# Gated delta rule of a two-block model: 64-token chunks with both directions on the partition halves, in place of 128-token tiles and a preparation stage

## The diff under test

The preparation stage is gone, and with it the DRAM tensors qk and gs. `gdn_loop` is rewritten: it takes chunks of 64 tokens, with the forward chunk on partitions 0 to 63 and the chunk of the reversed direction on 64 to 127, and all eight heads in one step, in two groups of four. It computes the gates once at the start, for all chunks, and the norms of q and k within the loop: squares on ScalarE, sums on VectorE, the power and the scaling of k on GpSimd. Each of the 19 rounds of the program holds parts of several steps: loads and norms for chunk i + 2, transposes, decays and products of keys for i + 1, the inverse of i (its matrix I - M; five multiplications, of which the powers' transposes are made by matmuls too), and values, output and state of i - 1. Matmuls for the two directions stand next to each other in the program. The rounds are written out, not a hardware loop. Four PSUM banks go round among 19 results a round.

```diff
-def gdn_prep(nc, c2, dab, a_log, dt_bias, half, qk, gs):
...
-def gdn_loop(nc, ident, qk, c2, gs, tri, out):
...
+DC = 64
+NCH = S // DC
+def gdn_loop(nc, ident, c2, dab, a_log, dt_bias, tri, half, out):
+    R, Z, rounds = range(NCH), range(2), range(-2, NCH + 1)
+    HG = DH // 2
+    W, NB, U = HG * P, 4, DH * DC
+    order = [("KS", 0), ("KS", 1), ("Tk", 0), ("Tk", 1), ("Tq", 0), ("Tq", 1), ("z", 0), ("z", 1), ("E", 0),
+             ("qS", 0), ("qS", 1), ("KK", 0), ("QK", 0), ("Az", 0), ("Az", 1), ("Sf", 0), ("Sb", 0), ("Sf", 1), ("Sb", 1)]
+    ahead = {"Tk": 1, "Tq": 1, "E": 1, "KK": 1, "QK": 1}
+    ring = {}
+    for i in rounds:
+        for kind, g in order:
+            j = i + ahead.get(kind, -1)
+            if j in R:
+                ring[kind, g, j] = len(ring)
...
+        r_, z_, t1 = ([st.sb(f"{n}{g}", [P, W]) for g in Z] for n in ("r", "z", "t1"))
+        S_, Sd = ([st.sb(f"{n}{d}", [P, DH * P]) for d in Z] for n in ("S", "Sd"))
+        pmp = [st.ps(f"pm{g}", [P, 2, HG * DC]) for g in Z]
+        xp = [st.ps(f"x{g}", [P, BANK]) for g in Z]
+        bank = [st.ps(f"b{b}", [P, BANK]) for b in range(NB)]
...
+        def filled(engine, kind, g, j):
+            m = ring[kind, g, j]
+            engine.wait_ge(full[m % NB], m // NB + 1)
+            return bank[m % NB], (free[m % NB], 1)
+        def taken(engine, kind, g, j):
+            m = ring[kind, g, j]
+            engine.wait_ge(free[m % NB], m // NB + 1)
...
+                for i in rounds:
...
+                        gp.tensor_tensor(heads(rr[:], DC), row8(u[:]), col(gam[:, jp, :], DC), ALU.mult).then_inc(rr_ok, 1)
+                    if js in R:
...
+                        for g in Z:
+                            for d in Z:
+                                if js:
+                                    taken(gp, ("Sf", "Sb")[d], g, js - 1)
+                                c = slice(g * W, (g + 1) * W)
+                                gp.tensor_tensor(heads(Sd[d][:, c], P), heads(S_[d][:, c], P), col(de[d][:, js, g * HG:(g + 1) * HG], P), ALU.mult).then_inc(sd_ok, 1)
+                    if i in R:
...
+                        gp.tensor_tensor(heads(kl[i % 2][:], P), heads(kn[i % 2][:], P), col(tl[:, i, :], P), ALU.mult).then_inc(kl_ok, 1)
+                    if jp in R:
...
+                        gp.tensor_tensor(heads(e2[:], DC), heads(e2[:], DC), col(beta[:, jp, :], DC), ALU.mult).then_inc(eb_ok, 1)
+                        gp.wait_ge(eb_ok, jp + 1)
+                        gp.tensor_tensor(heads(e2s[:], DC), heads(e2[:], DC), row8(ms[:]), ALU.mult).then_inc(es_ok, 1)
+                        if jp:
+                            taken(gp, "QK", 0, jp - 1)
+                        gp.tensor_tensor(heads(e2i[:], DC), heads(e2[:], DC), row8(u[:]), ALU.mult).then_inc(es_ok, 1)
+                        taken(gp, "KK", 0, jp)
+                        gp.tensor_tensor(heads(x0[jp % 2][:], DC), heads(mt0[jp % 2][:], DC), row8(idq[:]), ALU.add).then_inc(x0_ok, 1)
+                    if jn in R:
+                        gp.wait_ge(eps_ok, jn + 1)
+                        gp.tensor_tensor(ss[:, jn, :], ss[:, jn, :], half.to_broadcast([P, 2 * DH]), ALU.pow).then_inc(pow_ok, 1)
+                        gp.wait_ge(pow_ok, jn + 1)
...
+                        gp.tensor_tensor(heads(kn[jn % 2][:], P), heads(k[jn % 2][:], P), col(ss[:, jn, 0:DH], P), ALU.mult).then_inc(kn_ok, 1)
...
+                def begin(kind, g, j):
+                    m = ring[kind, g, j]
+                    if m >= NB:
+                        te.wait_ge(free[m % NB], m // NB)
+                    return bank[m % NB], (full[m % NB], 1)
+                def turned(kind, g, j, src):
+                    o, done = begin(kind, g, j)
+                    for h in range(HG):
+                        tr = te.transpose(o[:, h * P:(h + 1) * P], src[:, (g * HG + h) * P:(g * HG + h + 1) * P], ident)
+                    tr.then_inc(*done)
+                def keyed(kind, j, right):
+                    o, done = begin(kind, 0, j)
+                    for g in Z:
+                        for h in range(HG):
+                            c = slice((g * HG + h) * DC, (g * HG + h + 1) * DC)
+                            for d in Z:
+                                mm = te.matmul(o[lane[d], c], kt[g][j % 3][:, h, lane[d]], right[g][j % 3][:, h, lane[d]], start=True, stop=True)
+                    mm.then_inc(*done)
+                def on_state(kind, g, j, left):
+                    o, done = begin(kind, g, j)
+                    for h in range(HG):
+                        for d in Z:
+                            mm = te.matmul(o[lane[d], h * P:(h + 1) * P], left[g][j % 3][:, h, lane[d]],
+                                           S_[d][:, (g * HG + h) * P:(g * HG + h + 1) * P], start=True, stop=True)
+                    mm.then_inc(*done)
+                def small(kind, g, j, left, first, right):
+                    o, done = begin(kind, g, j)
+                    for h in range(HG):
+                        for d in Z:
+                            mm = te.matmul(o[lane[d], h * P:(h + 1) * P], left[lane[d], (first + h) * DC:(first + h + 1) * DC],
+                                           right[lane[d], h * P:(h + 1) * P], start=True, stop=True)
+                    mm.then_inc(*done)
+                def inverse(g, i, b):
+                    c = lambda h, o=0: slice(o + h * DC, o + (h + 1) * DC)
+                    if b == 0:
+                        taken(te, "KK", 0, i)
+                        if i:
+                            te.wait_ge(pm_ev[g], 6 * i)
+                        for h in range(HG):
+                            for d in Z:
+                                mm = te.matmul(pmp[g][lane[d], 0, c(h)], mt0[i % 2][lane[d], c(h, g * HG * DC)], idq[lane[d], :], start=True, stop=True)
+                        mm.then_inc(pm_mm[g], 1)
+                        return
+                    te.wait_ge(pm_ev[g], 6 * i + b)
+                    low = pm[g][(b - 1) % 2]
+                    if b <= 5:
+                        for h in range(HG):
+                            mt = [mt0[i % 2][lane[d], c(h, g * HG * DC)] if b == 1 else low[lane[d], 1, c(h)] for d in Z]
+                            for d in Z:
+                                mm = te.matmul(pmp[g][lane[d], 0, c(h)], mt[d], low[lane[d], 0, c(h)], start=True, stop=True)
+                            if b < 5:
+                                for d in Z:
+                                    mm = te.matmul(pmp[g][lane[d], 1, c(h)], low[lane[d], 0, c(h)], mt[d], start=True, stop=True)
+                        mm.then_inc(pm_mm[g], 1)
+                    if b >= 2:
+                        n = b - 1
+                        if n == 1:
+                            te.wait_ge(x0_ok, i + 1)
+                        if 5 * i + n > 1:
+                            te.wait_ge(x_ev[g], 5 * i + n - 1)
+                        for h in range(HG):
+                            for d in Z:
+                                right = x0[i % 2][lane[d], c(h, g * HG * DC)] if n == 1 else xb[g][(n - 1) % 2][lane[d], c(h)]
+                                mm = te.matmul(xp[g][lane[d], c(h)], low[lane[d], 0, c(h)], right, start=True, stop=True)
+                        mm.then_inc(x_mm[g], 1)
+                for i in rounds:
+                    jp, js = i + 1, i - 1
+                    if i in R:
+                        for g in Z:
+                            inverse(g, i, 0)
+                    if js in R:
+                        for g in Z:
+                            if js:
+                                taken(te, "Sf", g, js - 1)
+                                taken(te, "Sb", g, js - 1)
+                            on_state("KS", g, js, kt)
+                    if i in R:
+                        for g in Z:
+                            inverse(g, i, 1)
+                    if jp in R:
+                        te.wait_ge(kn_ok, jp + 1)
+                        turned("Tk", 0, jp, kn[jp % 2])
+                        turned("Tk", 1, jp, kn[jp % 2])
+                        te.wait_ge(q_in[jp % 2], 32 * (jp // 2 + 1))
+                        turned("Tq", 0, jp, q[jp % 2])
+                        turned("Tq", 1, jp, q[jp % 2])
+                    if i in R:
+                        for g in Z:
+                            inverse(g, i, 2)
+                    if js in R:
+                        for g in Z:
+                            taken(te, "KS", g, js)
+                            te.wait_ge(x_ev[g], 5 * js + 5)
+                            small("z", g, js, xf[g][js % 2], 0, r_[g])
+                    if jp in R:
+                        te.wait_ge(rr_ok, jp + 1)
+                        o, done = begin("E", 0, jp)
+                        for d in Z:
+                            mm = te.matmul(o[lane[d], :], us[lane[d], :], rr[lane[d], :], start=True, stop=True)
+                        mm.then_inc(*done)
```

(187 more changed lines are left out.)

423 lines of the change are left out of this document (143 added, 280 removed).

## The computation

```python
def l2_norm(t):
    return t * lax.rsqrt(jnp.sum(t * t, axis=-1, keepdims=True) + EPS)

def gdn_chunked(q, k, v, g, beta):          # [B,H,L,128], c = 64
    g = jnp.cumsum(g.reshape(b_, h_, n, c), axis=-1)
    diff = g[..., :, None] - g[..., None, :]
    decay = jnp.where(tri, jnp.exp(jnp.where(tri, diff, 0.0)), 0.0)
    k_beta, v_beta = k * beta[..., None], v * beta[..., None]
    lower = jnp.where(strict, jnp.einsum('bhntd,bhnsd->bhnts', k_beta, k) * decay, 0.0)
    unit_lower = lower + jnp.eye(c)
    u = triangular_solve(unit_lower, v_beta)
    w = triangular_solve(unit_lower, k_beta * jnp.exp(g)[..., None])
    attn = jnp.where(tri, jnp.einsum('bhntd,bhnsd->bhnts', q, k) * decay, 0.0)
    k_tail, q_dec = k * jnp.exp(g_last[..., None] - g)[..., None], q * jnp.exp(g)[..., None]

    def step(state, inp):                   # over the chunks, in order
        v_new = u_c - jnp.einsum('bhtd,bhdv->bhtv', w_c, state)
        o = jnp.einsum('bhtd,bhdv->bhtv', q_c, state) + jnp.einsum('bhts,bhsv->bhtv', a_c, v_new)
        state = dec_c[..., None, None] * state + jnp.einsum('bhsd,bhsv->bhdv', k_c, v_new)
        return state, o

q = l2_norm(to_heads(cq, GDN_HEADS)) * (GDN_DK ** -0.5)
k = l2_norm(to_heads(ck, GDN_HEADS))
g_f = -jnp.exp(a_log_f) * jax.nn.softplus(a_f + dt_bias_f); beta_f = jax.nn.sigmoid(b_f)   # and for b
o = gdn_chunked(q, k, v, g_f, beta_f) + rev(gdn_chunked(rev(q), rev(k), rev(v), rev(g_b), rev(beta_b)))
```

## The kernel as it stood

| | |
|---|---|
| median of 3 runs | 6166.89 us (6164.3 to 6213.27) |
| span of the profiled execution | 6157.5 us |
| PE busy | 4514.5 us (73%) |
| DVE busy | 2181.0 us (35%) |
| ACT busy | 1457.8 us (24%) |
| POOL busy | 869.0 us (14%) |

### Profiler output for the unedited kernel

The page is one execution under the profiler, slowest core; times in us unless marked ns, Lnnn a source line. Parts: engine busy times, 40 slices in busy tenths (PEclk is TensorE's granted clock), DMA queues, the critical chain, the costliest instruction groups (busy, mean ns, idle before and its releaser), DMA issues. The chain is left out here.

```text
span 6157.5 us, 65375 instructions
## 1 busy us (share of the span) xinstructions
PE 4514.5 (73%) x23274; PEld 3534.3 (57%) x23274; DVE 2181.0 (35%) x3047; ACT 1457.8 (24%) x2579; POOL 869.0 (14%) x788
## 2 busy tenths in 40 slices
PE   6697996728588888648988882866888883256993
PEld 1696774727333344637986661425888883155662
DVE  1312444350355555241105425234434435621112
ACT  0012333100233333110112214113444443211111
POOL 0000000000133333000001100003323324301001
PEclk8897555769699989869999995987999996576997
DMA  5221002231100000232222113542101112345994
GB/s 195 95 75 48 16 12 82 69 145 43 28 3 2 3 2 1 96 134 85 83 79 74 49 66 117 118 124 96 41 31 38 39 33 114 136 177 201 340 324 163
DMA packets 377204, 550.53 MB, mean 89 GB/s; under 512 B 95685, under 2 KB 263493, under 8 KB 373749
## 3 DMA queue, kind: packets, MB, share of 16 engines
q1 hardware_dynamic: 362602, 506.46, 24.9%
q0 software_dynamic: 7568, 25.70, 1.1%
q10 hardware_dynamic: 6912, 16.78, 0.7%
HBM read 394.23 MB, written 154.58 MB: 89 GB/s over the span
## 5 line engine op out<-in xcount | busy, mean ns | idle before, releaser
L444 PE MATMUL in_ps_p<-in_wh,h 128*128 128x352 f32 (+1 forms) x1536 | 353.3, 317 | 27.1 <-DVE in_wl L458 27.1
L444 PE MATMUL out_ps_p<-out_wh,m 128*128 128x256 f32 (+1 forms) x1408 | 293.1, 307 | 58.7 <-DVE out_wl L458 58.7
L1334 ACT ACTIVATE lq_p<-lq_ps_s 128x512 f32<-128x512 f32 x320 | 189.5, 595 | 466.1 <-PE lq_ps_s L1270 465.0
L444 PE MATMUL rest__ps_p<-rest__wh,h 128*128 128x388 f32 x1024 | 266.4, 341 | 20.2 <-DVE rest__wl L458 20.2
L444 PEld LDWEIGHTS in_ps_p<-in_wh,h 128*128 128x128 f32 x1536 | 264.5, 191 | 27.7 <-issue 15.6
L444 PEld LDWEIGHTS out_ps_p<-out_wh,m 128*128 128x128 f32 x1408 | 233.0, 195 | 70.7 <-issue 41.9
L1533 PE MATMUL cg_ps_p<-h,cg_wh 128*128 128x512 f32 x768 | 249.5, 407 | 14.2 <-POOL cg_wl L1512 14.2
L2771 PE MATMUL ex_ps_g<-ex_wgu,ex_xt 128*128 128x256 f32 x1024 | 234.5, 388 | 27.0 <-ACT ex_xt L2805 13.3
L444 PE MATMUL in_ps_p<-in_wl,h 128*128 128x352 f32 (+1 forms) x768 | 242.6, 316 | 0.0
L2771 PEld LDWEIGHTS ex_ps_g<-ex_wgu,ex_xt 128*128 128x128 f32 x1024 | 195.9, 194 | 60.4 <-DVE ex_xt L2822 19.3
L1439 POOL TENSOR_TENSOR lq_acc<-lq_acc,lq_p 128x512 f32<-128x512 f32 x128 | 163.7, 1279 | 400.4 <-ACT lq_p L1334 400.4
(11 more groups left out here) (562 smaller groups left out, 10005.3 us busy)
## 6 DMA issues: line engine op xcount, KB each, us to landing
ex_wgu<-in_moe_w_gate_dram SPq DMA_DIRECT2D x32, 1024.0 KB
ex_wgu<-in_moe_w_up_dram SPq DMA_DIRECT2D x32, 1024.0 KB
ex_wd<-in_moe_w_down_dram SPq DMA_DIRECT2D x32, 1024.0 KB, 9.6
ada_w<-in_w_ada_dram SPq DMA_DIRECT2D x12, 2048.0 KB
yb<-ex_y SPq DMA_DIRECT2D x32, 512.0 KB, 6.4
p<-in_o SPq DMA_DIRECT2D x8, 1760.0 KB, 6.8
rest__w<-in_w_in_dram SPq DMA_DIRECT2D x8, 1552.0 KB, 9.9
rest<-rest__o SPq DMA_DIRECT2D x8, 1552.0 KB, 6.8
```

What stands on the lines that cost most here:

```text
L444: mm = te.matmul(ps[n % NB][:, 0:cw], a, b, start=n_ == 0, stop=n_ == len(todo) - 1)
L1334: act.activation(pt[e][t % NBUF][:], ps[e][t % 2][:], ACT.Exp, scale=scale).then_inc(exp_s, 1)
```

## A guess before measuring

It took TensorE to bound the loop: about 40 us a step over 17 steps plus 25 us of set-up and fill make a 705 us stage in place of 1031, 325 less, so 5840 us, range 5690 to 6080.

## Timing with the edit

The kernel now needs 7.7% less time.

The kernel takes 5700.84 us (median of 4 runs), 0.923 of the time before (95% interval 0.9185 to 0.9276). Some executions run in a slower state (one of these four took 5861.5 us), and the ratio is of fast ones. The profiled execution's span is 5696.4 us. The stage ahead of the delta rule, which no kernel here changes, took 232 to 278 us in some executions and 398 us in others, so the experiments are compared by the length of the delta-rule stage in their profiled execution: from the last state update of the stage ahead to the first load of the stage behind.

What follows compares the result with a forecast made beforehand.

Steps and rivals of the forecast that it cites:

- ideal overlap: Delta-rule loop: paired matmuls overlap ideally with short waits, 32 us a step, kernel at 5700 us; no chance of its own.
- The stretch of the change is 1031 us, its loop bound by TensorE, its preparation on the path: Delta-rule stage before: 94 us of preparation, all on the path, and 937 us of loop, TensorE busy 801.8 us there.
- Without overlap the new form is no better for TensorE than the old one, 60 us a step: New loop's matmuls one after another: 39 + 18 + 3 = 60 us a step, against 58 an iteration before.
- The pairs overlap: New loop: pairs of 64-row matmuls on opposite quarters of TensorE's array were expected to overlap; no separate size.
- But not twofold, because four short records per matmul must still be issued: TensorE's paired matmuls: 0.085 us for 64 columns, 0.14 for 128, giving 23 + 11 + 3 = 37 us a step.
- Waits of the inverse's chain on copies add 3 us, the step takes 40 us: New loop: 37 us of TensorE work, with waits of the inverse's chain on copies about 40 us a step.
- Seventeen steps and 25 us of set-up: Whole new stage: 17 steps plus 25 us of set-up and fill, 705 us in place of 1031.
- The norms and decays inside the loop are off the path: New loop: they add 13 to 16 us a step each on VectorE, ScalarE and GpSimd, under TensorE's time.
- The clock might fall with half the array idle: TensorE in the new loop, or pairs not overlapping: 62 us a step, kernel at 6220 us; slower had chance 0.07.

## Looking back

### Why the prediction was right, and which term was too large

The kernel went from 6166.89 us to 5700.84 us, 466 less; the delta-rule stage became 477.3 us shorter, while the stage ahead of it happened to take 14 us more in the profiled execution. 5700.84 is 11 us above the low end of the predicted 5690 to 6080 and 139 below the forecast of 5840. It is what the prediction had named for ideal overlap (32 us a step, 5700), a case that it did not expect; part of that match is chance, since by its count the stage would have taken 569 us, and it took 555.6. **The main cause is that TensorE works on both directions at once.** With 64-token chunks every matmul of the recurrence fills at most half of the array's columns or half of its rows, the two directions lie on opposite halves, and the two matmuls of a pair run side by side. With the two directions put on the same half and the shapes, the number and the order of the loop's matmuls left as they were, the delta-rule stage took 890.3 us in place of 555.6: the overlap is worth 334.7 of the 477.3 us that the stage became shorter. The preparation stage, run again ahead of the new loop, cost 91.2 us. The last 51.4 us are the balance of a shorter step without overlap (53.1 us against 58.0, 16 times, is 79 us less) and a longer set-up, fill and drain: 41 us outside 16 steps in the run on one half against 14 us before (1032.9 less 91.2 of preparation less 16 times 58.0).

Point by point:

- *The stretch of the change is 1031 us, its loop bound by TensorE, its preparation on the path.* Right. From the last state update of the stage ahead to the first load of the stage behind it measured 1032.9 us. With the preparation run as well, ahead of the new loop, that stretch took 91.2 us more, in one profiled execution; the one undisturbed whole time of that run is 64.5 us more, a gap that differences outside the stage can make (26 us between two other executions). The loop's iteration is 58.0 us: the 874 us of the prediction hold 15 iterations and 4.5 us from one direction's copy to the other's.
- *Without overlap the new form is no better for TensorE than the old one, 60 us a step.* Right in substance. TensorE was busy 801.8 / 16 = 50.1 us an iteration before, at a granted clock of 0.91, and 53.1 us a step with both directions on one half, at 1.00. So the smaller chunks alone save TensorE nothing. What that case did save was waits: 7.9 us an iteration before, none on one half. The 60 was too high because it took 1.15 us for eight 64-column matmuls, 0.14 each, from the duration of their row, which holds the drain of the last one: on one half such a row lasts 1.09 us but the next follows after 0.93, which is 0.116 each. With that, 272 x 0.117 + 80 x 0.22 + 3 is 52.4 us.
- *The pairs overlap.* Right, and this carried the result: a 64-column matmul took 0.117 us on one half and 0.058 on two. The Trainium skill states it as a rule of the array in "TensorEngine Tiling (Array Packing)", section Key Properties: different tiles can execute weight loads and matmuls in parallel. The trace agrees.
- *But not twofold, because four short records per matmul must still be issued: 0.085 us for 64 columns, 0.14 for 128.* **This is the step that missed: the term for TensorE's work was too large.** The trace shows 0.058 and 0.11, a factor of 2.0 for both. No row showed a limit of issue; it was a caution without a measurement. Worked again with the measured rates, 272 x 0.058 + 80 x 0.11 + 3 is 27.6 us in place of 37, and TensorE was busy 29.6.
- *Waits of the inverse's chain on copies add 3 us, the step takes 40 us.* The size of the waits was right (2.8 us a step) by luck, for the cause was another: all that TensorE waited for in twelve steps were the scaled k (31.7 us) and a bank that VectorE had not yet read (1.9 us), and nothing of the inverse. The step was 32.5 us, and 17 x 7.5 = 128 of the 149 us by which the stage fell short of the forecast 705 are this one term. *Seventeen steps and 25 us of set-up* were the rest: 17 x 32.5 + 25 = 578, against 555.6. The first and last rounds hold only part of the work; the first three gaps between steps took 75.2 us together, where three full ones take 97.
- *The norms and decays inside the loop are off the path.* Right for the work, wrong for the order. VectorE, ScalarE and GpSimd are busy 14.6 to 16.5 us of a step of 32.5. But a chain runs through the norms: VectorE's last sum of a round, the power on GpSimd (2.90 us), the scaling of k there (1.90 us), the transposes of k; and it is what TensorE waits 2.6 us a step for. With k scaled ahead of that power the stage was 7.3 us longer and not the expected 40 to 45 shorter. The power then delayed TensorE by another way: VectorE waited 3.0 us for it before it read the keys on the state out of PSUM, and the transposes of q waited for that bank. No run freed both ways, so what the norms cost in all stays open.
- *The clock might fall with half the array idle.* It did not: granted 0.94 over the stage and 0.97 over twelve full steps, in which TensorE was busy 91% of the time.
- The spreading of the inverse between the parts of the other steps, part of the change's name, is worth little: with the seven multiplications of the inverse in one piece at the head of a round the stage was 28.7 us longer, 1.8 us a step.

### What to carry to other kernels

Before trusting a re-blocking, sum TensorE's work twice, with and without overlap; here the smaller chunks alone left TensorE at 53 us a step, no less than before, and putting two independent chains on opposite halves of the array brought 30. Where two matmuls each use half of the rows or half of the columns, place them on opposite halves and alternate them in the program: half by half they still overlapped in part, at 39 us a step. Read a step's length from full steps alone, as the short rounds at the start pull an average down (here from 32.5 to 31.0 us, and from 53.1 to 49.75 without overlap). When TensorE waits a little for one engine, follow the chain back to its start before moving anything: here two engines hung on one 2.9 us power, and freeing one of them left the wait as long as it was.

### What the runs showed of the hardware

- Matmuls that share all 128 rows and differ only in their half of the columns (0.11 us for 128 columns), and those that share all columns and differ only in rows (the state update, whose two directions start together, 0.11 us each), overlap as fully as those that share neither (0.058 us for 64 columns). On one half the same shapes took 0.22 and 0.117 us.
- Both directions of a result wrote to one PSUM bank at the same time, on partitions 0 to 63 and 64 to 127, at the full paired rate of 0.058 us.
- The overlap isn't bound to neighbours in the program. With all matmuls of one half ahead of the other's in each result, matmuls of one half started ahead of ones of the other half that stand earlier in the program (a product into the inverse at 4406.64, powers of the other half still at 4406.69 and 4406.75), and a step took 38.9 us, between 32.5 with alternating halves and 53.1 on one half.
- A product of 128x8 elements on VectorE took 1.76 us in every step, where a difference of 128x4 before took 0.16 at its shortest and 0.78 in the median. In the step looked at it ended when the scaling of k on GpSimd beside it ended (4389.47 and 4389.46 us). With k scaled ahead of the power it took 0.96 us, and again it ended with the operation on GpSimd beside it (4295.29 and 4295.27). That GpSimd's operation held it is not tested.
